# Input tables of a state-space mixer with the states on partitions, two thirds of them formed during the projection

## What was changed

GpSimd forms a quad's table with the states on the partitions (et_form): b_cols and a slice of the powers, kept in DRAM as pk_scr, are small loads, and broadcasts are made by the operands' strides. Three operations of 128x512 make the real half, three the imaginary one, and each half is stored to DRAM (et_scr). Quads 0 to 9 are formed in the projection after the slot weights, quads 10 to 15 in the quads. ScalarE issues one load of 512 KB for each quad into one of three buffers ET. TensorE turns its four groups' real halves (turn_e, ri = 0) after the states of the quad before, the imaginary ones after that quad's strips and units, into PSUM bank 4, which the strips use too (quad 0 is turned before the projection's last tile, its imaginary half in bank 5), and ScalarE copies each half to E. The turns of the powers themselves, their eight stores (store_p) and the loads of PT and BT are gone. W9 and the gate's bias come back one quad later. The sums for h_own are formed at the last tile of the projection, after the fourth gate sum, not two tiles before; their memory moved.

```diff
 
         u_scr = scratch("u_scr", [NQ, L, SH, GQ, NC])
-        p_scr = scratch("p_scr", [NQ, L, 2, GQ, 128])
+        pk_scr = scratch("pk_scr", [128, NQ, L * 2 * GQ])
...
-        PT, BT, E = [], [], []
-        for s, (i, j, k) in enumerate(((0, 1, 2), (4, 5, 6))):
-            PT.append(halves[i](f"PT{s}", [128, 2, GQ, 128]))
-            BT.append(halves[j](f"BT{s}", [128, 2, GQ, 128]))
-            E.append(halves[k](f"E{s}", [128, GQ, 2, 128]))
-        TG = halves[3]("TG", [128, 2, 2, GQ * 64])
+        ET = [halves[i](f"ET{s}", [128, 2, GQ, 128]) for s, i in enumerate((0, 1, 4))]
+        E = [halves[i](f"E{s}", [128, GQ, 2, 128]) for s, i in enumerate((2, 6))]
+        et_out += [halves[3](f"et_out{i}", [128, GQ, L, SH]) for i in (3, 4)]
+        et_tmp += [halves[5]("et_tmp1", [128, GQ, L, SH])]
+        et_b += [halves[5]("et_b1", [128, 2, GQ, 2, SH])]
+        et_p += [halves[5]("et_p1", [128, 2, L, 2, GQ])]
...
-            def load_tables(q):
-                s = q % 2
-                sp.dma_start(PT[s][:, :, :, :].rearrange("p ri g n -> p (ri g n)"),
-                             p_scr[q].rearrange("t ri g n -> t (ri g n)").unsqueeze(1).broadcast_to([L, SH, 2 * GQ * 128])) \
-                    .then_inc(sm(f"pt_loaded{s}"), 16)
-                sp.dma_start(BT[s][:, :, :, :].rearrange("p ri g n -> p (ri g n)"),
-                             a["b_rows"][q].rearrange("h ri g n -> h (ri g n)").unsqueeze(0).broadcast_to([L, SH, 2 * GQ * 128])) \
-                    .then_inc(sm(f"bt_loaded{s}"), 16)
-
-
-            sp.wait_ge(sm("w_used"), W_TILES - 3)
-            sp.wait_ge(sm("p_stored"), 16 * 2 * GQ)
-            for q in range(2):
-                load_tables(q)
             sp.wait_ge(sm("w_used"), W_TILES - 2)
             sp.wait_ge(sm("h_own_ready"), 1)
...
+            def turn_e(q, ri):
+
+                if ri == 0:
+                    pe.wait_ge(sm(f"et_loaded{q % 3}"), 16 * (q // 3 + 1))
+                if q == 0:
+                    pe.wait_ge(sm("u_evicted"), NM - 1)
+                elif ri == 1:
+                    pe.wait_ge(sm("strip_evicted"), q)
+                for g in range(GQ):
+                    mm = pe.transpose(ps[:, 5 if q == 0 and ri else 4, 128 * g:128 * (g + 1)], ET[q % 3][:, ri, g, :], ident[:, :])
+                mm.then_inc(sm("e_turned"), 1)
+
...
+                if t == W_TILES - 2:
+                    for ri in range(2):
+                        turn_e(0, ri)
...
             def states(q):
                 s = q % XRING
                 pe.wait_ge(sm(f"x_quad{q % XRING}"), 16 * (q // XRING + 1))
-                pe.wait_ge(sm("e_ready"), q + 1)
+                pe.wait_ge(sm("e_ready"), 2 * q + 2)
                 if q > 0:
                     pe.wait_ge(sm("s_read"), q)
                     pe.wait_ge(sm("own_copied"), q)
@@ -682,8 +685,8 @@
             def strips(q):
                 pe.wait_ge(sm("f_ready"), q + 1)
                 pe.wait_ge(sm("bz_ready"), q + 1)
-                if q > 0:
-                    pe.wait_ge(sm("strip_evicted"), q)
+                if q + 1 < NQ:
+                    pe.wait_ge(sm("e_ready"), 2 * q + 3)
...
                 states(q)
 
+                if q + 1 < NQ:
+                    turn_e(q + 1, 0)
...
+                if q + 1 < NQ:
+                    turn_e(q + 1, 1)
 
...
 
                 if t % 4 == 1 and t >= 13:
                     u_evict(M1 - 1 + (t - 13) // 4)
+            def load_et(q):
+
+                act.wait_ge(sm(f"et_stored{et_half(2 * q)[0]}"), et_half(2 * q)[1])
+                act.wait_ge(sm(f"et_stored{et_half(2 * q + 1)[0]}"), et_half(2 * q + 1)[1])
+                if q >= 3:
+                    act.wait_ge(sm("e_turned"), 2 * (q - 2))
+                act.dma_start(ET[q % 3][:, :, :, :].rearrange("p ri g c -> p (ri g c)"), et_scr[q].rearrange("p ri c -> p (ri c)")) \
+                    .then_inc(sm(f"et_loaded{q % 3}"), 16)
+
+            def e_evict(q, ri):
+
+                act.wait_ge(sm("e_turned"), 2 * q + ri + 1)
+                if q >= 2:
+                    act.wait_ge(sm("s_done"), q - 1)
+                act.activation(E[q % 2][:, :, ri, :], ps[:, 5 if q == 0 and ri else 4, :].rearrange("p (g n) -> p g n", g=GQ), ACT.Copy).then_inc(sm("e_ready"), 1)
+
+            act.wait_ge(sm("w_used"), W_TILES - 3)
+            for q in range(3):
+                load_et(q)
...
+                if q + 1 < NQ:
+                    e_evict(q + 1, 1)
+                if q + 3 < NQ:
+                    load_et(q + 3)
...
+                if t == W_TILES - 1:
                     dve.wait_ge(sm("gate_used"), GATE_PIECES)
-                    dve.wait_ge(sm("weights_stored"), 16)
+                    dve.wait_ge(sm("gate_summed"), 4)
                     own_sum(0)
                     own_sum(1)
...
 
             gp.wait_ge(sm("pd_stored"), 16 * 4)
             slot_weights()
+            def et_load(q):
+
+                i, s = int(q >= QA), q % 2
+                gp.dma_start(et_b[i][:, s, :, :, :], a["b_cols"][q]).then_inc(sm(f"eb_loaded{s}"), 16)
+                gp.dma_start(et_p[i][:, s, :, :, :].rearrange("p t ri g -> p (t ri g)"), pk_scr[:, q, :]).then_inc(sm(f"ep_loaded{s}"), 16)
+
+            def et_form(q):
+
+                i, s = int(q >= QA), q % 2
+                gp.wait_ge(sm(f"eb_loaded{s}"), 16 * (q // 2 + 1))
+                gp.wait_ge(sm(f"ep_loaded{s}"), 16 * (q // 2 + 1))
+                b = [et_b[i][:, s, :, ri, :].unsqueeze(2).broadcast_to([128, GQ, L, SH]) for ri in range(2)]
+                p = [et_p[i][:, s, :, ri, :].rearrange("p t g -> p g t").unsqueeze(3).broadcast_to([128, GQ, L, SH]) for ri in range(2)]
+                for ri in range(2):
+                    n = 2 * q + ri
+                    slot = et_half(n)[0]
+                    if n >= (2 * QA + 2 if i else 3):
+                        gp.wait_ge(sm(f"et_stored{slot}"), et_half(n)[1] - 16)
+                    to = et_out[slot][:, :, :, :]
+                    TT(to, b[0], p[ri], ALU.mult)
+                    link(TT(et_tmp[i][:, :, :, :], b[1], p[1 - ri], ALU.mult))
+                    link(TT(to, to, et_tmp[i][:, :, :, :], ALU.add if ri else ALU.subtract))
+                    gp.dma_start(et_scr[q][:, ri, :], to.rearrange("p g t h -> p (g t h)")).then_inc(sm(f"et_stored{slot}"), 16)
+
+            gp.wait_ge(sm("weights_stored"), 16)
+            gp.wait_ge(sm("pk_stored"), 16)
+            for q in range(2):
+                et_load(q)
+            for q in range(QA):
+                et_form(q)
+                if q + 2 < QA:
+                    et_load(q + 2)
+
...
             gp.wait_ge(sm("w_used"), W_TILES - 3)
+            for q in range(2):
+                et_load(QA + q)
+            form = QA
             for q in range(NQ):
                 s = q % 2
-                gp.wait_ge(sm(f"pt_loaded{s}"), 16 * (q // 2 + 1))
-                gp.wait_ge(sm(f"bt_loaded{s}"), 16 * (q // 2 + 1))
-                if q >= 2:
-                    gp.wait_ge(sm("s_done"), q - 1)
-                for h in range(2):
-                    gs = slice(2 * h, 2 * h + 2)
-                    t0, t1 = (TG[:, i, :, :] for i in range(2))
-                    bt, pt = (x[s][:, :, gs, :].rearrange("p ri g n -> p ri (g n)") for x in (BT, PT))
-                    TT(t0, bt, pt[:, 0:1, :].broadcast_to([128, 2, GQ * 64]), ALU.mult)
-                    link(TT(t1, bt, pt[:, 1:2, :].broadcast_to([128, 2, GQ * 64]), ALU.mult))
-                    tr = [t_.rearrange("p ri (g n) -> p ri g n", g=2) for t_ in (t0, t1)]
-                    TT(E[s][:, gs, 0, :], tr[0][:, 0, :, :], tr[1][:, 1, :, :], ALU.subtract)
-                    link(TT(E[s][:, gs, 1, :], tr[0][:, 1, :, :], tr[1][:, 0, :, :], ALU.add))
-                gp.sem_inc(sm("e_ready"), 1)
...
+                if form < NQ and (q >= 2 or q == 0):
+                    et_form(form)
+                    if form + 2 < NQ:
+                        et_load(form + 2)
+                    form += 1
```

More of the change, by code:

```diff
@@ L44 @@
 NROWM = 15
+QA = 10
 FRING = 6
@@ L64, in hybrid_block @@
         u_scr = scratch("u_scr", [NQ, L, SH, GQ, NC])
-        p_scr = scratch("p_scr", [NQ, L, 2, GQ, 128])
+        pk_scr = scratch("pk_scr", [128, NQ, L * 2 * GQ])
+        et_scr = scratch("et_scr", [NQ, 128, 2, GQ * 128])
         wt_scr, w9_scr = scratch("wt_scr", [128, SG, 2, OC]), scratch("w9_scr", [128, NPAST, 2, SG])
@@ L136, in hybrid_block @@
         c_in = p0("c_in", [128, 2, KT])
-        pT = [in_row(4 + i)(f"pT{i}", [SG, L // 2, 2, 128]) for i in range(2)]
         P, names = {}, ("lre", "lim", "ldt", "dt", "zr", "zi", "n", "t", "r", "p", "e", "y", "y8", "sh", "s1", "s8h", "s8", "cm",
@@ L147, in hybrid_block @@
         ptmp = [in_row(8 + i)(f"ptmp{i}", [128, L, 2, SG]) for i in range(2)]
-        pk = in_row(10)("pk", [128, L, 2, SG])
+        pk = in_row(10)("pk", [128, NQ, L, 2, GQ])
         step = in_row(7)("step", [128, 2, SG])
```

(49 more changed lines are left out.)

## What the kernel has to compute

```python
lam = lax.complex(lam_re, lam_im)
dt = jnp.exp(log_dt)[:, None]
a_bar = jnp.exp(lam * dt)
b_bar = ((a_bar - 1.0) / lam)[..., None] * lax.complex(b_re, b_im)
bu = lax.complex(jnp.einsum('blgh,gnh->blgn', ug, b_bar.real),
                 jnp.einsum('blgh,gnh->blgn', ug, b_bar.imag))
a = jnp.broadcast_to(a_bar, bu.shape)
_, hs = lax.associative_scan(_linear_combine, (a, bu), reverse=reverse, axis=1)
y = einsum('blgn,ghn->blgh', hs.real, c_re) - einsum('blgn,ghn->blgh', hs.imag, c_im)
```

## Baseline

| what | value |
|---|---|
| time before, median of 3 runs | 834.48 us (829.79 to 835.23) |
| the profiled execution | 830.45 us |
| its span, slowest core (7) | 828.7 us |
| spans of the cores | 809.1 to 828.7 us |
| PE busy | 602.3 us (73%) |
| DVE busy | 487.0 us (59%) |
| POOL busy | 367.7 us (44%) |
| ACT busy | 215.7 us (26%) |
| DMA | 172.45 MB, mean 208 GB/s |
| chain that ended last | PE 37%, DMA 21%, POOL 15%, DVE 13% |

### Its profile

The page is one execution under the profiler, slowest core; times in us unless marked ns, Lnnn a source line. Parts: engine busy times, 40 slices in busy tenths (PEclk is TensorE's granted clock), DMA queues, the critical chain, the costliest instruction groups (busy, mean ns, idle before and its releaser), DMA issues.

```text
span 828.7 us, 11832 instructions; the slowest of 8 cores (809.1 to 828.7 us)
## 1 busy us (share of the span) xinstructions
PE 602.3 (73%) x4664; PEld 393.8 (48%) x4664; DVE 487.0 (59%) x657; ACT 215.7 (26%) x416; POOL 367.7 (44%) x460
## 2 busy tenths in 40 slices
PE   2654488888989999999528527756748195998694
PEld 0010145444878788888314316633536084543242
DVE  6988494955433454450492779789758969400105
ACT  3570535343821111110000034112041224210011
POOL 1004754749497000000879079957799981000000
PEclk9995579889999999999878859987878589999698
DMA  8989877887327888657987967698867534958961
GB/s 230 322 223 285 294 249 221 247 233 214 112 58 210 217 231 221 202 161 146 216 221 225 261 175 191 164 227 254 231 193 192 165 103 109 325 209 221 287 229 51
DMA packets 75202, 172.45 MB, mean 208 GB/s; under 512 B 9701, under 2 KB 30437, under 8 KB 74249
## 3 DMA queue, kind: packets, MB, share of 16 engines
q1 hardware_dynamic: 52346, 138.97, 57.8%
q10 hardware_dynamic: 21248, 27.28, 12.9%
q0 software_dynamic: 1552, 5.44, 2.2%
HBM read 154.74 MB, written 12.71 MB: 202 GB/s over the span
## 4 chain that ended last, share of the span: by engine, by line
PE 37%; DMA 21%; POOL 15%; DVE 13%; ACTq 5%; ACT 3%; issue 3%; SPq 3%; DVEq 0%; POOLq 0%
PE ps L486 7%; PE ps L487 7%; PE ps L488 6%; DMA BT<-in_b_rows 6%; PE ps L637 5%; DMA ada_buf<-in_ada_mod 4%; DMA w<-in_out_w 3%; DMA gate_w<-in_ada_gate 3%; POOL hz L1512 3%; ACTq L939 2%; SPq L333 2%; POOL TG L1588 2%; DMA u_scr<-ust 2%; POOL TG L1589 2%; PE ps L519 2%
## 5 line engine op out<-in xcount | busy, mean ns | idle before, releaser
L486 PE MATMUL ps<-h,w_hi 128*128 128x512 f32 (+1 forms) x384 | 144.3, 376 | 9.0 <-DVE w_lo L1198 4.8
L487 PE MATMUL ps<-h,w_hi 128*128 128x512 f32 (+1 forms) x384 | 139.8, 364 | 0.0
L488 PE MATMUL ps<-h,w_lo 128*128 128x512 f32 (+1 forms) x384 | 138.6, 361 | 0.0
L1588 POOL TENSOR_TENSOR TG<-BT,PT 128x512 f32<-128x512 f32 x32 | 44.3, 1385 | 180.1 <-DMA BT<-in_b_rows 176.5
L674 PE MATMUL ps<-X,E 128*128 128x160 f32 x256 | 51.5, 370 | 73.5 <-POOLq L1593 47.1
L486 PEld LDWEIGHTS ps<-h,w_hi 128*128 128x128 f32 x384 | 74.1, 193 | 41.4 <-issue 27.2
L674 PEld LDWEIGHTS ps<-X,E 128*128 128x128 f32 x256 | 48.4, 246 | 81.2 <-issue 77.9
L488 PEld LDWEIGHTS ps<-h,w_lo 128*128 128x128 f32 x384 | 74.0, 193 | 11.7
L487 PEld LDWEIGHTS ps<-h,w_hi 128*128 128x128 f32 x384 | 74.4, 194 | 10.5
L590 PE MATMUL ps<-w,h_own 128*128 128x512 f32 x128 | 62.8, 635 | 18.8 <-DMA w<-in_w_z 18.8
L519 PE MATMUL ps<-ada_buf,cs 128*2 128x256 f32 x512 | 50.4, 499 | 34.6 <-DMA ada_buf<-in_ada_mod 28.9
(11 more groups left out here) (258 smaller groups left out, 1103.9 us busy)
## 6 DMA issues: line engine op xcount, KB each, us to landing
ada_buf<-in_ada_mod SPq DMA_DIRECT2D x64, 512.0 KB, 6.9
gate_w<-in_ada_gate SPq DMA_DIRECT2D x32, 512.0 KB, 5.0
w<-in_w_z SPq DMA_DIRECT2D x32, 512.0 KB
w<-in_out_w SPq DMA_DIRECT2D x32, 512.0 KB
x_in<-in_xT SPq DMA_DIRECT2D x8, 1280.0 KB, 17.9
w<-in_w_pool SPq DMA_DIRECT2D x16, 512.0 KB
w<-in_glu_w SPq DMA_DIRECT2D x16, 512.0 KB
PT<-p_scr ACTq DMA_DIRECT2D x14, 512.0 KB
```

Source lines behind the costliest of these rows:

```text
L486: pe.matmul(dst, wh, ah, start=start, stop=False, skip_group_check=True)
L487: pe.matmul(dst, wh, al, start=False, stop=False, skip_group_check=True)
L488: return pe.matmul(dst, wl, ah, start=False, stop=stop, skip_group_check=True)
L1588: TT(t0, bt, pt[:, 0:1, :].broadcast_to([128, 2, GQ * 64]), ALU.mult)
```

## A guess before measuring

The prediction took the quads to be bound by their tables' DMAs. Its terms, -46.8 + 16 + 5 + 4 + 3 = -19 us, gave 815 us, between 794 and 838 us, with a 0.70 chance of faster by over 1%.

## On the chip

Slower: a run takes 1.5% more time than it did.

The kernel became slower by about 1.5%: 842.86 us (median of 10 executions, 837.12 to 852.13) against 830.67 us of the kernel before in the same session (822.22 to 843.89); the ratio is 1.0146, with a 95% interval of 1.0085 to 1.0207. In some executions of every kernel the cores of one die, or of both, show a lower granted clock than the others and take some per cent longer: medians are over all executions, ratios over the others alone, and no ratio is given where only one was left. The profiled execution of after took 846.45 us, its slowest core (core 0) 844.7 us.

A forecast was written before the change was run, and what follows sets the result against it.

The forecast's parts named there:

- ten quads' tables fit there: In the projection: GpSimd idle, TensorE busy all the time, DMA engines at 0.67, so ten quads' tables fit; +3 us.
- a load that the stores may hold up: In the projection: 5 MB of stores may hold up a gate or weight load, +3 us.
- 46.8 us of waits for the loads of BT: In the quads: waits of 26.05 us and 20.71 us on a load of BT leave the path, -46.8 us.
- 16 us for TensorE's turns: In the quads: eight turns at 2.0 us a quad, 32 us in sixteen quads, half filling idle time; +16 us.
- 5 us for ScalarE's copies: In the quads: half of one 0.69 us copy stands between second turn and next states after overlap; some +5 us.
- The prediction's strongest counter-case: Quads: bank 4 turn-copy chain costs 48 us, weight loads replace BT's wait; start's 7 us stay: 843 us; slower by >1%: 0.15.
- the sum for h_own is formed later: At the start of the quads: the sum waits for the last gate sum, delaying ScalarE's first loads and copy; +4 us.

## Review

### Why the prediction was wrong

**The main cause.** The kernel became slower because GpSimd's arithmetic for ten quads, moved into the projection with a DMA issue on GpSimd behind every half, holds up VectorE there, and VectorE's low weights then come too late for TensorE. The first quad's states started at 434.2 us instead of 403.2 us. With the arithmetic of the ten quads alone taken out of the changed kernel, and its stores and loads kept, one quad's to a tile, they started at 408.7 us and that kernel was 2.2% faster than the one before (ratio 0.9778, 0.9699 to 0.9856); with the arithmetic and twenty DMA issues of 8 KB alone added to the kernel before, they started at 435.3 us and it was 3.5% slower (1.0349, 1.0277 to 1.0422).

**The step that failed** is the sentence that GpSimd has been idle in the projection and TensorE busy all the time, "so ten quads' tables fit there". It gave 3 us to a load that the stores may hold up, and put the arithmetic itself at nothing. It looked at GpSimd, TensorE and the DMA share and not at VectorE, which feeds TensorE. Measured were 31.0 us at the first states, and 5.5 us of them were left without the arithmetic.

Two things make the delay. TensorE waited for low weights for 26.8 us instead of 7.2 us (means of the cores), and its granted clock fell. From 250 to 395 us on core 4 it was 1.00 before (2.4 GHz nearly all the time) and 0.91 after (parts of it at 1.2 GHz). TensorE was busy for 139 us of those 145 us on that core before and for 118 us after, so the clock fell on an engine with more pauses, not fewer. The parts can be told apart on cores 2 to 5, where the clock of the projection has no level but 1.2 and 2.4 GHz, as before. There the first states came 29.3 us later. Between the first and the last matmul of the projection TensorE idled 19.5 us longer, and the same 1,152 matmuls took 251.6 us of its time instead of 239.4 us, at a granted clock of 0.93 instead of 0.97. That is 31.7 us; the rest of the stretch took 2.4 us off.

**The kernel before had shown it**, in a stretch that the prediction didn't read. VectorE's products for the taps on core 7, first while GpSimd does nothing, then beside GpSimd's operations for E:

```profile
393.07 0.49 DVE L1345 TENSOR_TENSOR TV<-cq,pw 128x320 f32<-128x320 f32 x1 [11.37 <-DMA cq<-in_c_cols_q]
...
414.86 0.73 POOL L1591 TENSOR_TENSOR E<-TG 128x256 f32<-128x256 f32 x1
414.88 1.06 DVE L1345 TENSOR_TENSOR TV<-cq,pw 128x320 f32<-128x320 f32 x1
```

The same operation takes 0.49 us and 1.06 us. At that ratio an estimate from the 0.75 us of a gate sum puts the projection's gate sums at 1.6 us, which is near the 1.5 us that the arithmetic alone made of them. The Trainium skill, SBUF — State Buffer, section "Who interferes with whom", says that a VectorE instruction with two inputs in SBUF contends with a GpSimd instruction that reads SBUF. The gate sums and the low weights have two such inputs, and the traces agree: 0.75 us alone, 1.5 us beside the arithmetic.

**Why the parts don't add.** The arithmetic alone delayed the first states by 8 to 9 us (411.6 and 412.6 us), the stores, loads and new order alone by 5.5 us, both by 31.0 us. VectorE had slack: a tile of the projection takes TensorE about 7.25 us (29.0 us between two of TensorE's gate sums, which are four tiles apart, in the chain of the kernel before), and VectorE's four gate sums and one low weight need 3.7 us of it, so that it costs little to lengthen them to 1.5 us each fits the numbers, though no run shows the slack apart. The issues make a new kind of delay, and this one is shown: an operation that starts within one stood for both of the products that follow, 3.0 us instead of 1.5 us, 17.3 times on a core with 8 KB stores and never in the two kernels with the same arithmetic and no stores. With five quads early instead of ten there were 5.4 such operations, the first states came at 412.7 us and the kernel was faster than before (0.9908, 0.9860 to 0.9955).

**What was right.** The prediction took 46.8 us of waits for the loads of BT off the quads, and added 16 us for TensorE's turns and 5 us for ScalarE's copies: -25.8 us. The quads measured -22.6 us. In the means of the cores TensorE idled 66.8 us there instead of 107.5 us and was busy for 197.6 us instead of 179.4 us. That the sum came out near is luck in part, as terms inside were off in both directions. The eight turns of a quad took 1.27 us together, not 2.0 us, and the sixteen quads' turns some 20 us, not 32 us. But TensorE's strips waited 24.5 us in nine places on core 0 for ScalarE's copy out of the PSUM bank that the turns and the strips both use. The prediction's strongest counter-case had named that chain through one bank, at 48 us. The case gave 843 us and the kernel took 842.86 us, but not by its mechanism: it had nothing left of the quads' gain and 7 us at the start, and the truth was most of the gain and 31 us at the start. That the sum for h_own is formed later was put at 4 us; on core 0 the X load behind it landed at 435.27 us, the last copy of u had ended at 432.75 us, so about 2.5 us. In the means of the cores the first states follow TensorE's last matmul of the projection by 4.2 us, and by 7.0 us before. This term and the 3 us for the stores made 7 us, and the kernel that kept both and left the early arithmetic out came 5.5 us late.

**The end of the kernel, and what stays open.** From the last states on, the end took 139.3 us in the profiled execution of after and 129.8 us before. Most of the difference goes with TensorE's granted clock in that one execution. On cores 6 and 7 it was 0.89 and 0.92, and the end took 131 us, as before; on the other six it was 0.76 to 0.79, and the end took 134 to 147 us. Two rows of the same stretch, cores 2 and 7 (busy us of PE, PEld, DVE, ACT and POOL, then the granted clock, the DMA share and GB/s):

```profile
750.00:780.00 30.00, 30.00 (x58) 12.54 (x57) 0.00 (x0) 0.00 (x0) 0.00 (x0) 0.81 0.81 194
750.00:780.00 30.00, 20.92 (x45) 8.15 (x43) 0.00 (x0) 0.00 (x0) 0.00 (x0) 0.96 0.96 246
```

The clock records of the six cores stand at 0.81 for 101 to 110 us of the end, a level that no core of the kernel before shows. Cores 6 and 7 had it in the projection instead, cores 0 and 1 from 368 us on. With five quads formed early all eight cores had it at the end, and with the early arithmetic left out two had it, but with constants as inputs for the same products none had, and the end took 132.4 us. So the change doesn't bring it each time. A delayed projection alone didn't bring it: the two kernels with arithmetic and stores added to the one before, as late at the first states as the changed one (435.3 and 438.5 us), had none of it, and ends of 129 and 130 us. But with the arithmetic alone added, cores 6 and 7 had it in the projection and the quads, so it isn't the change's alone either. What brings it was not found. By the end of 132.4 us it is some 7 of the 18 us by which the cores of the profiled execution of after took longer.

### What to carry to other kernels

- An idle engine is not free room. Before work is moved onto GpSimd, look for the longest VectorE operations with two inputs in SBUF in that stretch, and for who waits for them. The price is read from any stretch of the same trace in which both run, against one in which VectorE runs alone.
- Where a stage has slack, half of a move can pay when the whole doesn't: five of ten quads made the kernel faster, ten made it slower. Vary the amount before giving the idea up, and look for DMA issues between GpSimd's products, as they cost more than the 0.59 us that one takes: twenty of them 22.7 us.

### What the runs showed of the hardware that was not expected

- A gate sum with two SBUF inputs that started in GpSimd's DMA issue, 0.25 us ahead of GpSimd's next product, ended behind it and behind the second product, which has no wait in between: 2.99 us where it takes 0.75 us alone, with the products at 1.12 and 1.10 us. Of the 19.3 gate sums and low weights on a core that started within an issue in the kernel with 8 KB stores, 16.5 were held like this. Starting first did not give them the turn. The Trainium skill, SBUF — State Buffer, section "SBUF: two separate sides", says that whichever of the two starts first gets the shared pair of ports for the whole instruction and that the other fully blocks. The traces show an operation blocked through whole products, and the order differs from the page's, if the start in the profile is when the operation asks. The measurement decides here.
- The issue itself holds nothing up: in the changed kernel without the early arithmetic a gate sum that started at 304.56 us on core 4, in the midst of issues from 304.36 to 305.45 us, took 0.75 us:

```profile
304.36 0.55 POOL L1570 DMA_DIRECT2D et_b<-in_b_cols  x1
304.56 0.75 DVE L1320 SCALAR_TENSOR_TENSOR gate_acc<-gate_w,cs,gate_acc 128x512 f32<-128x512 f32 x1 [4.70 <-DMA gate_w<-in_ada_gate]
304.90 0.55 POOL L1571 DMA_DIRECT2D et_p<-pk_scr  x1
```

  On a core 12.5 gate sums and low weights start within an issue there, and none takes over 0.76 us. The holding needs the issue and the products behind it. Why was not found.
- Beside the same arithmetic, twenty DMA issues with hardly any bytes (8 KB each) delayed the first states by 22.7 us, and 32 times the bytes by 3.2 us more (one profiled execution each).
- The records of the granted clock also show a level of 0.81 of full speed. It came and went on some cores within one execution: cores 6 and 7 of after had it in the projection and not at the end, cores 2 to 5 at the end and not in the projection.
